# First mixer of a two-block transformer: second gate block as three fp32r products, seven convolution taps split between ScalarE and VectorE

**Trace summary.** How to read it: one execution, slowest core, us unless ns; L and a number is a source line. 1 busy time by engine, 2 the same in 40 slices (tenths; PEclk the granted TensorE clock), 3 DMA queues, 4 the chain that set the end, 5 groups by cost and what they waited for, 6 DMA issues and landing times.

```text
span 3162.3 us, 39533 instructions
## 1 busy us (share of the span) xinstructions
PE 3126.2 (99%) x15905; PEld 2605.7 (82%) x15905; DVE 2216.8 (70%) x2558; ACT 1910.6 (60%) x2535; POOL 48.8 (2%) x67
## 2 busy tenths in 40 slices
PE   9999999999999999999999999999999999999998
PEld 7888588888887878988888889887888888888887
DVE  5559865655446566665755757667999999999998
ACT  5457554544455445655544457464777777777777
POOL 1000000000000000000000000000000000000000
PEclk9999999999999999999999999999999999999999
DMA  9444374664536444534464445346999999999995
GB/s 327 146 167 147 107 233 146 208 203 155 140 107 220 146 161 173 191 133 171 135 225 154 173 176 190 119 149 237 382 376 381 382 376 382 381 377 382 381 378 224
DMA packets 383080, 730.40 MB, mean 231 GB/s; under 512 B 13027, under 2 KB 152689, under 8 KB 382784
## 3 DMA queue, kind: packets, MB, share of 16 engines
q1 hardware_dynamic: 376576, 705.87, 62.6%
q0 software_dynamic: 6224, 22.16, 2.2%
q10 hardware_dynamic: 112, 0.05, 0.0%
HBM read 720.16 MB, written 7.86 MB: 230 GB/s over the span
## 4 chain that ended last, share of the span: by engine, by line
PE 92%; DVE 5%; ACT 2%; issue 0%; DMA 0%; SPq 0%; DVEq 0%; ACTq 0%
PE duo L1088 14%; PE duo L1090 14%; PE duo L1089 14%; PE acc L1088 8%; PE acc L1090 8%; PE acc L1089 8%; PE aux L1088 2%; PE aux L1089 2%; PE aux L1090 2%; PE aux L553 2%; PE duo L554 2%; PE duo L553 2%; PE aux L554 2%; PE duo L555 2%; PE aux L555 2%; PE acc L3052 1%
## 5 line engine op out<-in xcount | busy, mean ns | idle before, releaser
L1763 DVE TENSOR_TENSOR weights_split<-w,weights_split 128x1024 fp32r<-128x1024 f32 x672 | 792.2, 1221 | 80.2 <-ACT weights_split L1739 79.8
L1739 ACT ACTIVATE weights_split<-w 128x1024 fp32r<-128x1024 f32 x672 | 675.3, 1053 | 205.1 <-PE duo L1090 127.4
L1088 PE MATMUL duo<-weights_split,u_high 128*128 128x512 f32 x1776 | 697.8, 393 | 1.5 <-DVE u_low L1389 0.8
L1090 PE MATMUL duo<-weights_split,u_low 128*128 128x512 f32 x1776 | 691.8, 390 | 0.0
L1089 PE MATMUL duo<-weights_split,u_high 128*128 128x512 f32 x1776 | 691.4, 389 | 0.0
L427 DVE TENSOR_TENSOR w_low<-w,w_high 128x1024 fp32r<-128x1024 f32 x312 | 377.8, 1223 | 296.9 <-ACT w_high L418 295.2
L1233 DVE TENSOR_TENSOR weights_split<-w,weights_split 128x1024 fp32r<-128x1024 f32 x320 | 377.1, 1221 | 268.3 <-ACT weights_split L1221 268.1
L418 ACT ACTIVATE w_high<-w 128x1024 fp32r<-128x1024 f32 x312 | 326.6, 1057 | 321.7 <-PE acc L1090 80.3
L1221 ACT ACTIVATE weights_split<-w 128x1024 fp32r<-128x1024 f32 x320 | 320.7, 1054 | 238.9 <-PE duo L1090 139.8
L1088 PEld LDWEIGHTS duo<-weights_split,u_high 128*128 128x128 f32 x1776 | 333.5, 188 | 72.1 <-issue 3.0
L1090 PEld LDWEIGHTS duo<-weights_split,u_low 128*128 128x128 f32 x1776 | 333.4, 188 | 70.3
(11 more groups left out here) (449 smaller groups left out, 4906.4 us busy)
## 6 DMA issues: line engine op xcount, KB each, us to landing
w<-in_ffn_w_dram SPq DMA_DIRECT2D x130, 1024.0 KB, 7.8
w<-in_moe_w_gate_dram SPq DMA_DIRECT2D x112, 1024.0 KB, 7.8
w<-in_moe_w_up_dram SPq DMA_DIRECT2D x112, 1024.0 KB, 7.9
w<-in_moe_w_down_dram SPq DMA_DIRECT2D x112, 1024.0 KB, 9.6
w<-in_w_in_dram SPq DMA_DIRECT2D x92, 1024.0 KB, 7.3
w<-in_hyb_w_in_dram SPq DMA_DIRECT2D x18, 1024.0 KB, 8.1
w<-in_ffn_w_gate_dram SPq DMA_DIRECT2D x11, 1024.0 KB, 7.6
w<-in_ffn_w_up_dram SPq DMA_DIRECT2D x11, 1024.0 KB, 10.3
```

Of the source, the lines that this page charges most:

```text
L1088: pe.matmul(bank_out, x_hi, w_hi, start=first, stop=False, skip_group_check=True)
L1090: return pe.matmul(bank_out, x_lo, w_hi, start=False, stop=last, skip_group_check=True)
L1739: act.activation(units[:, place, 0, cut], src[:, cut], ACT.Copy).then_inc(sem("moe_high"), 1)
L1763: m = dve.tensor_tensor(units[:, place, 1, cut], src[:, cut], units[:, place, 0, cut], ALU.subtract)
```

**Old kernel.**

| | before |
|---|---|
| median of 3 runs | 3166.44 us (3164.78 to 3166.97) |
| profiled execution: time / span | 3164.2 / 3162.3 us |
| PE busy | 3126.2 us (99%) |
| DVE busy | 2216.8 us (70%) |
| ACT busy | 1910.6 us (60%) |
| mean granted clock of TensorE | 0.998 of full |

**Task.**

```python
def conv_ssd_mixer(u, w_in, conv_dw_w, conv_dw_b, conv_ln_g, conv_ln_b, ...):
    proj = u @ w_in
    ...
    conv_in, z, xbc, dt_raw = jnp.split(proj, [s0, s1, s2], axis=-1)
    ya = conformer_conv(conv_in, conv_dw_w, conv_dw_b, conv_ln_g, conv_ln_b)
    yb = mamba2_ssd(z, xbc, dt_raw, ...)
    return jnp.concatenate([ya, yb], axis=-1) @ w_out

def conformer_conv(u, w_dw, b_dw, ln_g, ln_b):
    val, gate = jnp.split(u, 2, axis=-1)
    hid = causal_depthwise_conv(val * jax.nn.sigmoid(gate), w_dw, b_dw)
    return jax.nn.silu(layer_norm(hid, ln_g, ln_b))
```

**Change tried.** Two things change, and what they need. First, gate 1 is computed in pieces, as three fp32r products, so there are four more ACT copies (`act_feed(1)`, one behind `act_ssm_begin(0..3)` and one behind each of the products of taps 11, 13 and 15) and four more DVE subtractions (one each behind the taps 9, 11, 13 and 15 of the chunks 0 to 3). Second, the taps 9, 11, 13, 19, 21, 26 and 28 of the chunks 4 to 7 become product taps. Their two buffers lie where `sg` was, and so `norm_y` writes its squares over `zs`.

```diff
+        LATER_PRODUCTS = [9, 11, 13, 19, 21, 26, 28]
 
         def dve_conv_taps(key, since, upto, part):
 
             w0 = stack_at("conv_dw_w")
             for k in range(since, upto):
-                if key == "A half" and k in PRODUCT_TAPS:
-                    dve.wait_ge(sem("tap_product"), at("tap_product", k))
-                    for c in (0, 2):
+                if k in (PRODUCT_TAPS if key == "A half" else LATER_PRODUCTS):
+                    c0 = part[0]
+                    dve.wait_ge(sem("tap_product"), at("tap_product", (key, k)))
+                    for c in (c0, c0 + 2):
                         dve.wait_ge(sem("conv_tap"), at("conv_tap", (key, k - 1, c + 1)))
-                        dve.tensor_tensor(hc[:, c:c + 2, :], hc[:, c:c + 2, :], product_at(k)[:, c:c + 2, :], ALU.add)\
+                        dve.tensor_tensor(hc[:, c:c + 2, :], hc[:, c:c + 2, :], product_at(key, k)[:, c - c0:c - c0 + 2, :],
+                                          ALU.add)\
...
-        def act_products(*taps):
-
+        def act_products(*taps, key="A half"):
+
+            series, c0 = (PRODUCT_TAPS, 0) if key == "A half" else (LATER_PRODUCTS, 4)
             for k in taps:
-                if k - 4 in PRODUCT_TAPS:
-                    act.wait_ge(sem("conv_tap"), at("conv_tap", ("A half", k - 4, 3)))
+                n = series.index(k)
+                if n >= 2:
+                    act.wait_ge(sem("conv_tap"), at("conv_tap", (key, series[n - 2], c0 + 3)))
...
+        def act_later_products(*taps):
+
+            act_products(*taps, key="A half 1")
...
+        later_products = [view(8432 + 1024 * i, 4, T) for i in range(2)]
...
-            for name, i, _ in KEYS_A[2:]:
-                pe_cols_fm(u, ("A", name, i))
+            pe_block_fm(("A", "g", 1))
+            pe_cols_fm(u, ("A", "v", 1))
             pe_cols_fm(u, ("A", "xbc", 2))
...
-                act.activation(sg[:, 4 * t:4 * t + 4, :], split(y[:, t, :], 4), ACT.Square, scale=D ** -0.5,
+                act.activation(zs[:, t, :], y[:, t, :], ACT.Square, scale=D ** -0.5,
...
             act_ssm_begin(*range(4))
-            act_products(*PRODUCT_TAPS[4:7])
+            act_feed(1)
+            for n in range(4, 7):
+                act_products(PRODUCT_TAPS[n])
+                act_feed(1)
             xbc_in(1)
...
             exponents(0)
+            act_later_products(9, 11)
             for g in range(2):
...
             z_out(1, 0)
+            act_later_products(13)
             norm_y(0)
             exponents(1)
+            act_later_products(19, 21)
             z_out(0, 1)
             turned_y(0)
             z_out(1, 1)
+            act_later_products(26, 28)
             act_root_table()
             act_feed(2)
             norm_y(1)
...
-            dve_conv_taps("A half", 7, TAPS, range(4))
+            for since, upto in ((7, 10), (10, 12), (12, 14), (14, 16)):
+                dve_conv_taps("A half", since, upto, range(4))
+                dve_feed(1)
+            dve_conv_taps("A half", 16, TAPS, range(4))
             gate_in(1)
```

More of the change, by code:

```diff
@@ L2035, in dve_conv_taps, with product_at @@
                        .then_inc(sem("conv_tap"), mark("conv_tap", (key, k, c)))
-        def product_at(k):
-            return tap_products[(k // 2) % 2]
+        def product_at(key, k):
+            if key == "A half":
+                return tap_products[(k // 2) % 2]
+            return later_products[LATER_PRODUCTS.index(k) % 2]
         def act_conv_begin(i):
@@ L2047, in act_conv_begin @@
                                scale=pcol("conv_dw_w", c)).then_inc(sem("conv_begun"), mark("conv_begun", c))
-        def act_products(*taps):
+        def act_products(*taps, key="A half"):
+            series, c0 = (PRODUCT_TAPS, 0) if key == "A half" else (LATER_PRODUCTS, 4)
             for k in taps:
-                if k - 4 in PRODUCT_TAPS:
-                    act.wait_ge(sem("conv_tap"), at("conv_tap", ("A half", k - 4, 3)))
+                n = series.index(k)
+                if n >= 2:
+                    act.wait_ge(sem("conv_tap"), at("conv_tap", (key, series[n - 2], c0 + 3)))
                 for c in range(4):
-                    m = act.activation(product_at(k)[:, c, :], cin[:, c, k:k + T], ACT.Copy,
-                                       scale=pcol("conv_dw_w", 8 * k + c))
-                m.then_inc(sem("tap_product"), mark("tap_product", k))
+                    m = act.activation(product_at(key, k)[:, c, :], cin[:, c0 + c, k:k + T], ACT.Copy,
+                                       scale=pcol("conv_dw_w", 8 * k + c0 + c))
+                m.then_inc(sem("tap_product"), mark("tap_product", (key, k)))
+        def act_later_products(*taps):
+            act_products(*taps, key="A half 1")
         def act_ssm_begin(*chunks):
```

**After the run.** About level: a run takes 0.13% more time than it did.

| | before | after |
|---|---|---|
| median | 3164.51 us (20 runs, 3162.82 to 3167.37) | 3168.62 us (20 runs, 3167.38 to 3171.36) |
| profiled execution: time / span | 3164.2 / 3162.3 us | 3168.05 / 3166.3 us |

After against before is 1.0013, 95% interval 1.0008 to 1.0019: 4.11 us more (the interval is 2.5 to 6.0 us). That is under the 0.2% that the prediction set as its bound, but it is not nothing. All times of this trace are 0.43 us later ahead of the change already (PE's fp32r block at 221.49 of the earlier trace rows starts at 221.92 here), so 0.43 is taken off wherever the two are set side by side.

A forecast was written before the change was run, and what follows sets the result against it. PE sets the pace (busy 3126.2 of 3162.3 us), with little spare time in the chain DVE, ACT, PE. Profiled 3164.2 + 4.1 = 3168.3 us, on the median 3170.5; range 3165.0 to 3175.

The forecast's parts named there:

- that execution lies 2.2 below the median of the runs: Last term of the sum: moves the profiled forecast of 3168.3 us to 3170.5 on the median, 3166.44 before the change.
- The gate block on PE: Second gate block, first mixer: ends at 269.04, 1.46 us earlier; its last piece waits 1.1 us for DVE.
- DVE's row with no gap: Four subtractions, 4.56 us, join DVE's taps: the 1.15 us wait goes, SSM taps start at 288.57, 3.34 later.
- PE's two waits: At the transposes PE waits 3.2 and 1.2 us for ACT's SiLUs, and is 3.3 us late from L2185.
- The clock: Around PE's new waits at the transposes: a fall is likely; one half-speed stretch adds 0 to 0.4 us.
- The first rival: Clock falls twice, or uncovered behind the wait at L2185: 6.1 us more (3172.5) or 7.4 (3173.8); chance 0.15.
- The product taps: Chunks 4 to 7: at most 0.3 us gained; taps 26 and 28 delay the square, PE 4.1 us late.
- PE's gain is kept: Rival: the chain through DVE has room, PE comes out 1.46 us early plus 0.3; 3164.7 to 3165, chance 0.10.
- the products of the first four chunks come late: Rival: ACT does the copies first, DVE waits 1 to 2 us; 3171.5 to 3172.5 us, chance 0.08.

The follow-up runs named there:

- the run with five fillers: The changed kernel plus five matmuls with unused results on PE ahead of the eight transposes; 3168.56 us, ratio 1.0012.
- Both runs with one part alone: The changed kernel with only the product taps, 3165.35 us, ratio 1.0001; with only the second gate block in fp32r pieces, 3168.52 us, ratio 1.0012.
- the reordered kernel: The changed kernel with all SSM taps earlier, four taps moved to the end, subtractions a tap earlier, ten product taps; 3161.32 us, ratio 0.9989.

**Why the prediction was right.**

**The size was right, the level was not.** The forecast was 4.1 us more; 4.11 was measured. That they agree to a hundredth is luck, since the interval is 2.5 to 6.0 us. The time is 1.9 below the 3170.5 foretold, for one term: "that execution lies 2.2 below the median of the runs". That median of three, 3166.44, was high: of 20 runs it is 3164.51, 0.3 above the profiled execution.

**The gate block on PE.** Foretold to end at 269.04, with a wait of 1.1; measured 269.21 (269.64 - 0.43) and 0.87. Right.

**DVE's row with no gap.** The SSM taps were foretold for 288.57 and started at 288.55, the 1.15 us wait gone. It is the step that turns the sign, and the run with the gate block alone shows it.

**PE's two waits.** Foretold 3.2 and 1.2, measured 3.02 and 0.97. L2197 was foretold for 311.37 and came at 311.59.

**The clock.** Foretold was one stretch at half speed, covered by 1.3 us of spare time and adding 0 to 0.4. It fell as foretold, and the run with five fillers had at the same place 1.22 us of wait instead; that run's trace is 270.86 - 269.64 = 1.22 later at the fp32 blocks already, so its row at 313.00 stands for 311.78 here, and the stretch made PE 312.02 - 311.78 = 0.24 us later. The first rival, an uncovered fall, did not happen in this trace. In part it did in the kernel with the subtractions a tap earlier (6.80 us at half speed, 0.8 later), so it is not excluded for the changed kernel's other runs, of which there is no trace. The kernel with the SSM taps first shows it whole, with its price: 2.1 us by the traces and 3.1 by the medians, against the 3.3 that the prediction gave two uncovered stretches. The Trainium skill, "TensorE: Matmul & The Clock Gate", section "Why this matters for your kernels", warns of idle gaps between bursts of matmuls. The trace agrees: behind waits of 3.02 and 4.61 us the clock was 0.50, behind the 0.99 of the earlier trace rows it stayed at 1.00. Where PE would have waited anyway, the fall cost the 0.24 us above.

**The product taps.** Hidden up to tap 21: no DVE tap in this trace waits for a product. Taps 26 and 28 put the square at 361.58 (foretold 361.6), and PE at the second turn of y waited 0.97 (1.1). Both runs with one part alone bear it out, and so does the wait's going with the square put first, which gave back 1.12 us in the trace (2.0 by the medians, whose interval holds both).

**The other rivals.** That PE's gain is kept is true only in the reordered kernel, where the SSM taps no longer stand behind all the taps of the chunks 0 to 3, so that the chain has room for the subtractions; that the products of the first four chunks come late is not seen.

**What to carry to other kernels.**

A faster block on the busiest engine is worth only what the chain behind its next wait has to spare; read that room (here 1.15 + 0.4 us) before adding work to an engine that runs without a gap. If the chain is fed by a row of work that nobody awaits yet, move that row behind it first: the gate block's fp32r, which made the kernel 3.8 us slower in the old order, made it 1 to 2 us faster in the new one. And price a fall of the clock by what stands behind it: it cost 0.24 us ahead of a wait of 1.22, and 2 to 3 us, for twice the length, without one.

**What the runs showed of the hardware.**

The runs of one kernel don't scatter evenly; they go with the mean granted clock. The changed kernel's 12 runs with a clock of 0.998 took 3167.38 to 3168.82 us, its 8 runs with 0.997 or 0.996 3168.37 to 3171.36. Which stretches run at half speed differs between runs far from any edit. These are the stretches that begin with the same eight transposes of later work (798.44 in before, 802.81 in after), in the profiled run of before and then of after:

```profile
798.60:802.00 3.40, 3.40 (x17) 0.50 0.00 0
```

```profile
802.90:806.30 3.40, 3.27 (x28) 1.00 0.02 5
```

At these transposes after is 802.81 - 798.44 = 4.37 us later, at DVE's next subtraction of weights (L427 at 808.22 and 805.15) 3.07. So a single pair of profiled runs may differ by more than a microsecond for no edit at all, and effects of one microsecond need the median of many runs.

A filler matmul with 512 fp32 columns is two records in the trace, of 0.44 us each (ten records in 4.46 us); taking it for one halved my first estimate of the fillers.
